# Both attention projections ahead of the loops, new places for the buffers, and query masks on POOL in a two-layer hybrid backbone

### What does this kernel compute?

```python
def _attention_group(q_l, k_l, v_l, q_c, k_c, v_c, q_norm_g, k_norm_g, sink, cos, sin, with_ctx_out):
    ...
    q_l = (_rope(_rms_norm(q_l.reshape(B, S, ATT_HEADS, HEAD_DIM), q_norm_g), cos, sin) * scale
           ).reshape(B, S, ATT_KV_HEADS, ATT_GROUP, HEAD_DIM)
    k_l = _rope(_rms_norm(k_l.reshape(B, S, ATT_KV_HEADS, HEAD_DIM), k_norm_g), cos, sin)
    ...

def _gla_chunk_scan(q, k, v, g, s0, include_diag):
    ...
    def step(state, xs):
        qi, ki, vi, gi = xs
        b = jnp.cumsum(gi, axis=-2)                                      # inclusive log-decay
        o_inter = jnp.einsum('bhcd,bhde->bhce', qi * jnp.exp(b), state)
        diff = b[..., :, None, :] - b[..., None, :, :]                   # (B, H, C, C, DK)
        decay = jnp.exp(jnp.where(mask[:, :, None], diff, -jnp.inf))
        att = jnp.einsum('bhid,bhjd,bhijd->bhij', qi, ki, decay)
        o_intra = jnp.einsum('bhij,bhje->bhie', att, vi)
        b_last = b[..., -1:, :]
        new_state = (jnp.exp(b_last[..., 0, :])[..., None] * state
                     + jnp.einsum('bhcd,bhce->bhde', ki * jnp.exp(b_last - b), vi))
        return new_state, o_inter + o_intra
    ...

def _token_mixers(...):
    ...
    att_l, att_c = _attention_group(aq_l, ak_l, av_l, aq_c, ak_c, av_c, q_norm_g, k_norm_g, sink,
                                    cos, sin, with_ctx_out)
    gla_l, gla_c = _gla_group(...)    # forward and backward scan, then RMS norm and a SiLU gate
    conv_l = cb_l * _short_conv(cc_l * ch_l, conv_w)
    y_lat = jnp.concatenate([att_l, gla_l, conv_l], axis=-1)             # (B, S, D_MIX)
    ...

def reference(...):
    for l in range(DEPTH):
        last = l == DEPTH - 1
        h_lat = _modulate(_rms_norm(x, norm_mix_g[l]), m_lat[0], m_lat[1])
        h_ctx = _modulate(_rms_norm(ctx, norm_mix_g[l]), m_ctx[0], m_ctx[1])
        y_lat, y_ctx = _token_mixers(h_lat @ w_in[l], h_ctx @ w_in[l], ...)
        x = x + m_lat[2] * (y_lat @ w_out[l])
        h_lat = _modulate(_rms_norm(x, norm_ffn_g[l]), m_lat[3], m_lat[4])
        ...
        x = x + m_lat[5] * _moe(h_lat, ...)    # router, best of 4 groups, top 2 of 16 experts
    return x
```

### What does the change do?

The order of `att_thread` becomes: both projections, the loop of head 0 (on PSUM banks 4 to 7), the convolution (banks 4 to 7), the loop of head 1 (banks 0 to 3). The buffers of BIG get new places: COS and SIN at the start of the region R0, under the x blocks of `w_stage`; both KM; the scan's buffers; and at the top, where `norm1` has its x, the KV, VX and WTM of the key and value projection. In the scan the queries instead of the keys are masked for the four heads, on POOL instead of DVE, so that the four score matmuls of 128 columns of a tile become one of 512; a square moves from DVE to ACT. POS, POSY and GATE are tracked in granules of 4 bytes instead of 64. A write no longer waits for the write before it where reads stand between them.

```diff
@@ -168,7 +168,7 @@
         rk = [k for v in reads if not v.excl for k in v.keys]
         wk = [k for v in writes for k in v.keys] + [k for v in reads if v.excl for k in v.keys]
         deps = set()
-        for k in rk + wk:
+        for k in rk:
             w = self.last_w.get(k)
             if w is not None:
                 deps.add(w)
@@ -176,6 +176,8 @@
             r = self.readers.get(k)
             if r:
                 deps.update(r.values())
+            elif k in self.last_w:
+                deps.add(self.last_w[k])
         waits = []
         for d in deps:
             Dd = self.ops[d]
...
-    POS = P.sbuf("POS", [128, 2, NT0], I32, G=64)
-    POSF = P.sbuf("POSF", [128, 2, NT0], F32, G=64)
-    POSY = P.sbuf("POSY", [128, 2, NT0], I32, G=64)
-    GATE = P.sbuf("GATE", [128, 2, NT0], F32, G=64)
+    POS = P.sbuf("POS", [128, 2, NT0], I32, G=4)
+    POSF = P.sbuf("POSF", [128, 2, NT0], F32, G=4)
+    POSY = P.sbuf("POSY", [128, 2, NT0], I32, G=4)
+    GATE = P.sbuf("GATE", [128, 2, NT0], F32, G=4)
     BASE = P.sbuf("BASE", [128, 17], F32)
...
     LGT = RSW
     RT = [A([288], F32) for _ in range(6)] + [A([72], F32) for _ in range(5)] + [A([NT], F32) for _ in range(3)]
     OHB = A([288], BF16)
+    assert A.at <= BIGB - 33792
+    A.at = BIGB - 33792
     XN = [A([8, 256], F32) for _ in range(2)]
+    YAO = A.at
...
     SQN = BIG.view(YBO, [8, 256], BF16)
     RSN = A([256], F32)
-    TMN = Ring([A([256], F32) for _ in range(2)])
 
     def gather_y(c, yar, ybr, ykeys):
         ya, ta = yar.next()
...
@@ -905,58 +909,64 @@
         for i in tiles:
             c = j * NT + i
             for k in range(2):
-                P.scatter(DR(tab_d, [("tab", c, k)]), POS[:, k, c:c + 1], TOK[:, c:c + 1], "tab%d" % k)
+                P.scatter(DR(tab_d, [("tab", c, k)]), POS[:, k, c:c + 1], TOK[:, c:c + 1], "tab%d%d" % (l, k))
 
 
     A = Alloc(BIG, R0, BIGB)
+    COS = A([T], BF16)
+    SIN = A([T], BF16)
+    CC = BIG.view(R0, [T], F32)
+    a2 = A.at
+    SQB = Ring([A([512], BF16) for _ in range(2)])
+    QN = Ring([A([512], BF16) for _ in range(2)])
+    RQ = Ring([A([512], F32) for _ in range(2)])
+    TQ1 = A([512], F32)
+    TQ2 = A([512], F32)
+    KN = A([512], BF16)
+    end = A.at
+    A.at = a2
+    ACC = A([T], F32)
+    A.at = a2
+    EX0 = Ring([A([512], BF16) for _ in range(4)])
+    RD0 = Ring([A([256], F32) for _ in range(2)])
+    A.at = end
+    WFM1 = Ring([(A([8, 128], BF16), "wfa%d" % k) for k in range(2)])
+    WFM2 = Ring([(A([8, 128], BF16), "wfb%d" % k) for k in range(2)])
+    KM = [A([2, T], BF16) for _ in range(2)]
+    g1 = A.at
+    GALL = A([NT, 256], BF16)
+    g2 = A.at
+    GLW = A([NT, 128], BF16)
+    E1 = Ring([A([512], F32) for _ in range(2)])
+    end = A.at
+    A.at = g2
+    SETS = Ring([(A([2, 128], BF16), A([2, 128], BF16), A([2, 4, 128], BF16)) for _ in range(2)])
+    ATM = A([2, 4, 128], BF16)
+    KBF = A([2, 128], BF16)
+    assert A.at <= end
+    A.at = end
     GQ = A([NT, 128], BF16)
     GK = A([NT, 128], BF16)
-    KV = A([NT, 384], BF16)
-    GALL = A([NT, 256], BF16)
     WRG = A([8, 256], BF16)
-    g2 = A.at
-    WTM = A([8, 512], BF16)
-    GLW = A([NT, 128], BF16)
-    E1 = Ring([A([512], F32) for _ in range(2)])
-    A.at = g2
-    EBS = Ring([A([2, 256], F32) for _ in range(2)])
     ENB = A([2, 128], F32)
-    KBF = A([2, 128], BF16)
-    SETS = Ring([(A([2, 128], BF16), A([2, 128], BF16), A([2, 4, 128], BF16)) for _ in range(2)])
-    ATM = A([2, 4, 128], BF16)
     S32 = A([2, 256], F32)
     SBF = Ring([A([2, 256], BF16) for _ in range(2)])
-    OSUM = A([2, 256], F32)
-    OSQ = A([2, 256], F32)
     OER = A([2, 256], F32)
     YBG = A([2, 256], BF16)
     SSH = A([2, 4], F32)
-    COS = A([T], BF16)
-    SIN = A([T], BF16)
+    KV = A([NT, 384], BF16)
     VX = A([NT, 5, 64], BF16)
-    WFM1 = Ring([(A([8, 128], BF16), "wfa%d" % k) for k in range(2)])
-    WFM2 = Ring([(A([8, 128], BF16), "wfb%d" % k) for k in range(3)])
-    def att_bufs(A):
-        r = {}
-        r["KM"] = A([2, T], BF16)
-        a2 = A.at
-        for k, dt in (("SQB", BF16), ("QN", BF16), ("KN", BF16), ("RQ", F32), ("TQ1", F32), ("TQ2", F32)):
-            r[k] = Ring([A([512], dt) for _ in range(2)])
-        end = A.at
-        A.at = a2
-        r["EX"] = Ring([A([512], BF16) for _ in range(4)])
-        r["RD"] = Ring([A([256], F32) for _ in range(2)])
-        A.at = a2
-        return r, end
-
-    a2 = A.at
-    AT0, _ = att_bufs(A)
-    CC = A([T], F32)
-    ACC = A([T], F32)
-    AT0["ps"], AT0["wfm"] = PS[4:8], WFM2
-    A1 = Alloc(BIG, g2 - 4096, g2 + 24704)
-    AT1, _ = att_bufs(A1)
-    AT1["ps"], AT1["wfm"] = PS[0:4], WFM1
+    wt = A.at
+    WTM = A([8, 512], BF16)
+    end = A.at
+    A.at = wt
+    EBS = Ring([A([2, 256], F32) for _ in range(2)])
+    OSUM = A([2, 256], F32)
+    OSQ = A([2, 256], F32)
+    assert A.at <= end
+    A1 = Alloc(BIG, g1, BIGB)
+    EX1 = Ring([A1([512], BF16) for _ in range(4)])
+    RD1 = Ring([A1([256], F32) for _ in range(2)])
 
     def load_wfm(l, ch, ring):
         w, tag = ring.next()
...
             if need:
                 P.tt(qb.all(), GQ[:, sl, :], eb[:, :, 0:128], ALU.mult)
-                P.tt(KBF.all(), GK[:, sl, :], ENB.all(), ALU.mult)
+                P.tt(kb.all(), GK[:, sl, :], ENB.all(), ALU.mult)
                 for s in range(2):
-                    P.tt(kb4[:, s, :, :], KBF[:, s, :].bc(1, [128, 4, 128]), HM4.all().bc(2, [128, 4, 128]), ALU.mult)
-            st[n] += [qb, kd, kb4]
+                    P.tt(qb4[:, s, :, :], qb[:, s, :].bc(1, [128, 4, 128]), HM4.all().bc(2, [128, 4, 128]), ALU.mult,
+                         eng="pool")
+            st[n] += [qb, kd, qb4, kb]
 
         def stage_c1(n):
             tl, dirs, sl = geo(n)
             need = with_ctx_out or n >= 2
-            eb, qb, kd, kb4 = st[n]
+            eb, qb, kd, qb4, kb = st[n]
             for s in range(2):
                 P.mm(PS[2][:, s * 256:(s + 1) * 256], kd[:, s, :], KV[:, tl[s], 128:384])
             if need:
                 for s in range(2):
-                    for h in range(4):
-                        P.mm(PS[s][:, h * 128:(h + 1) * 128], kb4[:, s, h, :], qb[:, s, :])
+                    P.mm(PS[s].all(), kb[:, s, :], qb4[:, s, :, :].re("p h q -> p (h q)"))
             for s in range(2):
                 d = dirs[s]
                 tcol = 127 if d == 0 else 0
...
             P.act(OER.all(), r3, AF.Exp, scale=-1.0)
-            P.tt(OSQ.all(), OSUM.all(), OSUM.all(), ALU.mult)
+            P.act(OSQ.all(), OSUM.all(), AF.Square)
...
             w2 = load_wfm(l, 13 + cc, WFM2)
-            w3 = load_wfm(l, 9 + cc, WFM2)
             for bi in blks:
                 t0, t1 = BLKS[bi]
                 P.copy(CC[:, t0:t1], proj(w, bi, pr.next()), eng="act")
+            w3 = load_wfm(l, 9 + cc, WFM2)
             for bi in blks:
                 t0, t1 = BLKS[bi]
...
-                kn = R["KN"].next()
+                kn = KN
                 P.tt(kn[:, 0:n], t1_[:, 0:n], t2_[:, 0:n], ALU.add)
-                P.ts(R["KM"][:, 0, t0:t1], kn[:, 0:n], HMASK[:, 0:1], ALU.mult)
-                P.ts(R["KM"][:, 1, t0:t1], kn[:, 0:n], HMASK[:, 1:2], ALU.mult)
+                P.ts(KM[kv][:, 0, t0:t1], kn[:, 0:n], HMASK[:, 0:1], ALU.mult)
+                P.ts(KM[kv][:, 1, t0:t1], kn[:, 0:n], HMASK[:, 1:2], ALU.mult)
 
         for n_ in range(len(items) + 2):
             if n_ < len(items):
...
@@ -1267,18 +1278,18 @@
             for _ in range(n):
                 emit_cast(k)
 
-        attn_proj(l, j, 0, blks, AT0)
+        attn_proj(l, j, 0, blks)
         k0 = P.nseq - 1
         some_casts(3)
         if l + 1 < nlayers and j == nb // 2:
             precast(l + 1, k0)
-        attn_loop(l, j, 0, with_ctx_out, AT0)
+        attn_proj(l, j, 1, blks)
+        some_casts(3)
+        attn_loop(l, j, 0, with_ctx_out, PS[4:8], EX0, RD0)
         some_casts(3)
         conv_part(l, j, blks)
         some_casts(3)
-        attn_proj(l, j, 1, blks, AT1)
-        some_casts(3)
-        attn_loop(l, j, 1, with_ctx_out, AT1)
+        attn_loop(l, j, 1, with_ctx_out, PS[0:4], EX1, RD1)
 
     def sink_setup(l):
         E32 = XB[0][:, 0, :]
```

More of the change, by code:

```diff
@@ L702, in build_program @@
     YB = Ring([(A([1024], F32), "yb%d" % k) for k in range(2)])
-    WA2 = [(BIG.view(YBO - 8192 + k * 4096, [8, 128], F32), "wy%d" % k) for k in range(2)]
+    WA2 = [(BIG.view(YAO + k * 4096, [8, 128], F32), "wy%d" % k) for k in range(2)]
     SQN = BIG.view(YBO, [8, 256], BF16)
     RSN = A([256], F32)
-    TMN = Ring([A([256], F32) for _ in range(2)])
     def gather_y(c, yar, ybr, ykeys):
@@ L1038, in stage_b2 @@
             eb = st[n][0]
-            qb, kd, kb4 = SETS.next()
+            qb, kd, qb4 = SETS.next()
+            kb = KBF
             P.tt(kd.all(), KV[:, sl, 0:128], eb[:, :, 128:256], ALU.mult)
@@ L1076, in stage_c2 @@
                 return
-            eb, qb, kd, kb4 = st.pop(n)
```

(33 more changed lines are left out.)

### What did one profiled run look like?

How to read it: one execution, slowest core, us unless ns; L and a number is a source line. 1 busy time by engine, 2 the same in 40 slices (tenths; PEclk the granted TensorE clock), 3 DMA queues, 4 the chain that set the end, 5 groups by cost and what they waited for, 6 DMA issues and landing times.

```text
span 10707.3 us, 118305 instructions; the slowest of 8 cores (10615.5 to 10707.3 us)
## 1 busy us (share of the span) xinstructions
PE 7140.8 (67%) x35858; PEld 3548.8 (33%) x36444; DVE 4202.7 (39%) x7654; ACT 3785.8 (35%) x6772; POOL 1282.4 (12%) x1396
## 2 busy tenths in 40 slices
PE   6677578568658688787567456736745676878743
PEld 5334324324324344333233132313313233433322
DVE  1644534535445322222364353536335352222224
ACT  2346246236335222222435343533534352222211
POOL 0000100100100222222100100020010003222222
PEclk7778768769769799998768776866777698999865
DMA  7025026045115466556514322441432245656689
GB/s 156 25 48 163 20 38 170 15 73 157 27 31 124 147 211 214 213 215 201 185 35 76 106 93 49 118 126 37 68 113 92 45 99 199 222 212 213 197 262 306
DMA packets 433288, 1365.17 MB, mean 127 GB/s; under 512 B 42528, under 2 KB 178464, under 8 KB 384032
## 3 DMA queue, kind: packets, MB, share of 16 engines
q0 software_dynamic: 123552, 671.65, 24.8%
q1 hardware_dynamic: 309120, 685.91, 19.3%
HBM read 1090.45 MB, written 501.56 MB: 149 GB/s over the span
## 4 chain that ended last, share of the span: by engine, by line
PE 42%; DMA 26%; issue 11%; DVE 10%; ACT 8%; another core or an unknown queue 2%; POOL 1%; DVEq 0%; ACTq 0%; SPq 0%; POOLq 0%
PE PS L336 39%; DMA BIG<-hs,BIG 13%; ACT BIG L357 8%; DVE BIG L360 6%; DMA tab<-TOK,POS 3%; PE PS L340 3%; DVE BIG L382 3%; DMA BIG<-xs 2%; DMA BIG<-ys,POSY 2%; DMA BIG<-tab,IDX 2%; DMA BIG<-wfmb 1%; DMA outT<-BIG 1%; DMA BIG<-woutb 1%; POOL BIG L331 1%
## 5 line engine op out<-in xcount | busy, mean ns | idle before, releaser
L336 PE MATMUL PS<-BIG 128*128 128x512 bf16 (+3 forms) x25830 | 5739.9, 373 | 1960.6 <-ACT BIG L357 926.3
L336 PEld LDWEIGHTS PS<-BIG 128*128 128x128 bf16 x26288 | 2564.8, 108 | 4754.6 <-issue 3083.1
L357 ACT ACTIVATE BIG<-PS 128x512 bf16<-128x512 f32 (+4 forms) x3232 | 1701.3, 542 | 2444.5 <-PE PS L336 2283.7
L360 DVE TENSOR_TENSOR BIG<-PS,BIG 128x512 bf16<-128x512 f32 (+4 forms) x1372 | 781.8, 574 | 1871.7 <-PE PS L340 825.7
L387 ACT COPY BIG<-PS 128x512 f32<-128x512 f32 (+4 forms) x900 | 651.1, 738 | 2161.9 <-PE PS L336 1062.7
L360 DVE TENSOR_TENSOR BIG<-BIG 128x256 bf16<-128x256 bf16 (+10 forms) x1382 | 818.4, 609 | 535.8 <-DMA xs<-BIG 244.2
L357 ACT ACTIVATE BIG<-BIG 128x256 f32<-128x256 f32 (+4 forms) x1246 | 747.0, 610 | 586.0 <-DVE BIG L382 399.4
L340 PE MATMUL PS<-CB,BIG 128*128 128x128 bf16 x4496 | 425.2, 240 | 759.3 <-DMA BIG<-hs,BIG 612.7
L388 DVE COPY BIG<-PS 128x512 f32<-128x512 f32 (+1 forms) x588 | 404.6, 688 | 1187.8 <-PE PS L336 1056.2
L340 PEld LDWEIGHTS PS<-CB,BIG 128*128 128x128 bf16 x4496 | 339.2, 107 | 971.8 <-issue 868.1
L382 DVE SCALAR_TENSOR_TENSOR BIG<-PS,MOD,BIG 128x512 f32<-128x512 f32 (+1 forms) x704 | 408.0, 624 | 568.4 <-PE PS L336 323.4
(11 more groups left out here) (79 smaller groups left out, 3753.1 us busy)
## 6 DMA issues: line engine op xcount, KB each, us to landing
ys<-BIG SPq DMA_DIRECT2D x98, 2048.0 KB
xs<-BIG SPq DMA_DIRECT2D x32, 2048.0 KB, 8.6
BIG<-w_ada_r SPq DMA_DIRECT2D x96, 512.0 KB, 5.8
xs<-BIG SPq DMA_DIRECT2D x40, 1024.0 KB, 6.9
BIG<-xT SPq DMA_DIRECT2D x36, 1024.0 KB, 6.9
BIG<-xs SPq DMA_DIRECT2D x36, 1024.0 KB, 6.4
hs<-BIG SPq DMA_DIRECT2D x136, 256.0 KB
BIG<-xT SPq DMA_DIRECT2D x64, 512.0 KB, 4.5
```

Of the source, the lines that this page charges most:

```text
L336: return self.op("pe", lambda e: e.matmul(out.ap, lhsT.ap, rhs.ap, start=start, stop=stop), reads=[lhsT, rhs], writes=[out])
L357: return self.op("act", lambda e: e.activation(out.ap, in_.ap, func, **kw), reads=reads, writes=[out])
L360: return self.op(eng, lambda e: e.tensor_tensor(out.ap, a.ap, b.ap, op), reads=[a, b], writes=[out])
```

### What were the times without the change?

| | before |
|---|---|
| time, median of 3 runs (lowest, highest) | 10805.03 us (10719.77, 10846.46) |
| the profiled execution: time, and span of its slowest core | 10708.86 us, 10707.3 us |
| PE / PEld busy | 7140.8 us (67%) / 3548.8 us (33%) |
| DVE / ACT / POOL busy | 4202.7 us (39%) / 3785.8 us (35%) / 1282.4 us (12%) |
| mean granted TensorE clock, slowest core | 0.777 |
| chain that ended last | PE 42%, DMA 26%, issue 11%, DVE 10%, ACT 8% |
| two loads of COS, layer 0 (second and third batch element) | 1312.61 and 2164.83 us |
| two loads of COS, layer 1 (first and second batch element) | 5507.67 and 6446.31 us |
| masks of the keys for the heads, DVE, from 1120 to 1960 us | x36, 24.5 us, mean 684 ns |

### Faster or slower?

New time over old: 0.8292, so faster.

The changed kernel takes 8947.17 us (median of 4 runs, 8876.87 to 9084.01) against 10825.74 us of the kernel before in the same comparison: ratio 0.8292, 95% interval 0.8112 to 0.8471. The profiled execution took 8876.87 us, its slowest core (core 5) a span of 8875.1 us. Some runs of the kernels in this study had a die at a lower granted clock; ratios leave them out, medians hold them, and so the lowest times are given beside the medians and are the better ones to compare.

What follows compares the result with a forecast made beforehand. The prediction held that no engine bounds the token mixing, but order does. Its terms, 8 x 190 + 300 = 1820 us, were cut to 1400, giving about 9400 us, range 8950 to 9900.

Steps and rivals of the forecast that it cites:

- Attention held behind the scan by a shared granule: Token mixing: SSH ends 32 bytes into the 256-byte granule where COS begins, so the load of COS waits for the scan.
- 150 us for each batch element from letting attention run beside the scan: Layer 0, 1160 to 1680 us: overlap cuts 520 us to about 370, 150 saved, counted for all eight batch elements.
- the attention loop at a granted clock of 0.50: Layer 0, after the scan: an attention loop runs alone, TensorE at the lower clock, VectorE at 8.5 of 40 us.
- the 370 us of VectorE's work: Stretch from 1160 to 1680 us: VectorE's work, about 250 + 120, sets what the 520 us can shrink to.
- 40 us from the hole before the scan: Key and value projection waits, TensorE at 12 of 40 us; buffers no longer under the output stage save 40 us each.
- 100 us three times from finer granules for the gates and places: Layer 1: next norm waits for routing; finer granules for GATE and POSY let it run beside the output stage, 300 us.
- Masks moved off VectorE: Head masks, 24.5 us on VectorE, move to POOL, which is almost idle; no saving of their own in the sum.
- The feared stall of the scan behind POOL's queue: POOL's masks queue behind scatters and casts, delaying both threads 150 us per batch element: 10950 us; chance of slower 0.03.
- Fewer waits give little: The new rule for waits in the whole kernel: claimed to give little, with no us in the sum.
- imperfect overlap: Total: fixed instruction orders rarely overlap fully and VectorE delays interleaved attention, so 1820 us was cut to 1400.

### Why was the prediction right in direction and on where the wait lay, and where its sum was wrong?

**The main cause.** The kernel takes 17% less time because false dependencies went, and two edits of a line or three in the old kernel bring the same gain. First, the arena is tracked in granules of 256 bytes, and a buffer of the scan (SSH) ended 32 bytes into one. Every buffer of attention behind it therefore shared a granule with its neighbour. COS, which all of attention needs, so waited for the scan, and ScalarE and TensorE took turns in the attention loop of head 0. With 224 bytes of padding alone the lowest time fell from 10766.8 to 9534.2 us. Second, each of the four gathers of a token tile waited for the gather before it, because a needless wait for an old write was counted on their common semaphore. With that wait dropped as well the kernel took 8882.3 us, ratio 0.8205 (0.8024 to 0.8387), against 0.8292 (0.8112 to 0.8471) for the whole change. Beside the two, the new places of all other buffers, the new order, the masks on POOL and the fine granules add nothing measurable. How the padding's gain divides among the granules that it frees is read from traces and was not isolated.

**Attention held behind the scan by a shared granule: right.** The prediction read this from SyncE's queue, where COS is loaded behind the scan at 1312.61 us, and from the layout. With the padding the load goes at 923.81 us, and the period of a batch element falls from 844 to 701 us in layer 0 and from 939 to 748 in layer 1.

**150 us for each batch element from letting attention run beside the scan: right in size, and that in part by luck.** The periods fell by 148 us in layer 0 and 184 in layer 1. But with COS held behind the scan again the changed kernel still had most of this: its periods were 754 and 791 us, only 58 and 37 us longer, and its lowest time rose by 435 us and not by 8 x 150 = 1200. The prediction took the attention loop at a granted clock of 0.50 for idle room because it stood alone. It was slow by itself: the loop of head 0 took 132 us where that of head 1 took 80, and ran, once it too was alone, at a clock of 1.00 and with ScalarE busy for 39.00 of 40 us. With the padding it took 72 us. The size was not derived soundly either: the 370 us of VectorE's work that were to bound the stretch of 520 us are 283 us in the trace.

**40 us from the hole before the scan: wrong.** The buffers of the key and value projection lie elsewhere, but TensorE is still idle for 49 of 80 us there, and was for 52 before.

**100 us three times from finer granules for the gates and places: wrong.** With granules of 64 bytes in the changed kernel the period of layer 1 is 752 us, with 4 bytes 754. At most the mixing of layer 1 gained about 100 us in all (3207 to 3108), not 300. The prediction took the idle stretch behind the routing for a wait on those tiles, without a row that named the tile.

**Masks moved off VectorE: nothing, as the sum had it.** Put back on VectorE they gave a ratio of 0.8309, against 0.8292. The feared stall of the scan behind POOL's queue did not come either: from its first step to its last the scan took 178 us with the masks on POOL and 185 on VectorE. That stall was priced at 8 x 150 = 1200 us and a time of 10950; taken off the 1400 us of saving, 1200 us would give about 10600.

**"Fewer waits give little": the step that failed most.** The prediction gave the new rule for waits no price. Between two kernels with the same instruction order the rule was worth 687 us: 514 in the expert phases, which went from 1441 to 1137 and from 1329 to 1119 us, and 181 in the mixing, less 8 in the rest. The page of the kernel before showed the wait plainly, `DMA BIG<-hs,BIG` at 13% of the chain that ended last. I looked at the mixing only, where the diff is long.

**The total.** The terms came to 1820 us, all in the mixing, and were cut to 1400 for imperfect overlap, without a row for the cut. The mixing gave about 1300 us and the expert phases 522, which had no term. The measured 8947 us lies 3 us below the lower end of the range, 8950 to 9900, and 453 us below the forecast of 9400; the expert phases more than make up that distance, and the mixing came near 1400 although most of the terms behind that number were wrong.

### What carries over to other kernels?

When a kernel tracks dependencies by granules, round every buffer to the granule; a load that waits for a stage it has nothing to do with, and a second load that waits for the first, is how a shared granule looks in a queue's timeline. In a loop it looks like two engines that take turns, neither of them full, where a twin of the loop runs at full pace. Look in the list of waits for transfers that wait for transfers of the same kind: a wait on a cumulative count asks for the newest one issued, not for the one meant. Before a large rewrite of layout and order, remove such false dependencies in the old kernel and time that; here it was all of the gain.

The Trainium skill, in "DMA: Bandwidth & Descriptors", section "Why a DMA increments its semaphore by 16 and not by 1", advises one semaphore for each slot in flight and not for each stream, so that no data is read before it has landed. Here the four gathers of a slot shared one, and the harm was of another kind: 253 waits of POOL for the gather just before, 1670.2 us in all. Without them the expert phases became 514 us shorter.

### What did the hardware show that I had not expected?

The mask operation on 128x512 bf16 took a median of 684 ns on VectorE (670 to 695, 272 of them, in the changed kernel with the masks put back there). On POOL, in the changed kernel (min, median and max ns):

```profile
L362 POOL TENSOR_TENSOR BIG<-BIG,HM x272: 1028/1086/3835, 347.5 to 6955.6; 128x512 bf16<-128x512 bf16 x136
```

Half of them took 1.09 us or less, and some almost four times as long. The Trainium skill, in "SBUF — State Buffer", section "Who interferes with whom", says that VectorE and GpSimd share a pair of ports, and that where they contend for it the one which comes second is blocked. The spread would fit that, but no run here isolates it.
